# Pooling's linear map multiplied into group a's weights on TensorE

**Trace summary.** The page is one execution under the profiler, slowest core; times in us unless marked ns, Lnnn a source line. Parts: engine busy times, 40 slices in busy tenths (PEclk is TensorE's granted clock), DMA queues, the critical chain, the costliest instruction groups (busy, mean ns, idle before and its releaser), DMA issues.

```text
span 428.1 us, 7386 instructions; the slowest of 8 cores (426.6 to 428.1 us)
## 1 busy us (share of the span) xinstructions
PE 398.0 (93%) x2424; PEld 215.4 (50%) x2424; DVE 241.3 (56%) x415; ACT 182.0 (43%) x323; POOL 117.7 (27%) x157
## 2 busy tenths in 40 slices
PE   0279999999999999999999999999999999999993
PEld 0243745444555665555555555555555555444441
DVE  0252665567889796943323232223367557788885
ACT  0616746887634323333222222221212221677775
POOL 1300640166810863020132221242113223200000
PEclk9997999999999999999999999999999999999999
DMA  7999997749995160085070000049750421497434
GB/s 164 225 289 344 238 161 133 190 56 162 172 158 81 17 85 2 0 113 84 2 96 10 0 2 0 2 47 158 141 198 2 113 83 57 96 309 292 162 160 168
DMA packets 28057, 51.07 MB, mean 119 GB/s; under 512 B 1522, under 2 KB 18290, under 8 KB 28004
## 3 DMA queue, kind: packets, MB, share of 16 engines
q0 software_dynamic: 17744, 18.88, 31.9%
q1 hardware_dynamic: 10132, 31.46, 22.7%
q10 hardware_dynamic: 144, 0.26, 0.2%
HBM read 60.65 MB, written 9.28 MB: 163 GB/s over the span
## 4 chain that ended last, share of the span: by engine, by line
PE 80%; DMA 6%; DVE 5%; POOL 3%; issue 3%; ACT 2%; DVEq 0%; ACTq 0%; POOLq 0%
PE pbk L366 39%; PE pbk L555 12%; PE pbk L517 7%; PE pbk L442 7%; PE pbk L522 7%; DMA w_scale<-w_ada 6%; PE pbk L464 5%; DVE psw L724 2%; DVE apool L733 1%; PE pbk L504 1%; PE pbk L453 1%; POOL psumT L1015 1%; PE pbk L400 1%; PE pbk L420 1%; POOL pfx L1009 1%
## 5 line engine op out<-in xcount | busy, mean ns | idle before, releaser
L1042 POOL TENSOR_TENSOR mergedT<-sma,smb 128x412 bf16<-128x412 bf16 (+1 forms) x40 | 41.9, 1047 | 136.7 <-DVE smb L894 136.7
L891 DVE TENSOR_TENSOR sma<-pbk,sma 128x412 bf16<-128x412 f32 (+1 forms) x40 | 23.5, 587 | 92.7 <-PE pbk L517 91.8
L366 PE MATMUL pbk<-hT,w_ma 128*128 128x412 bf16 (+1 forms) x320 | 62.4, 338 | 0.0
L366 PE MATMUL pbk<-hT,w_mb 128*128 128x412 bf16 (+1 forms) x320 | 62.4, 337 | 0.0
L656 ACT ACTIVATE sma<-pbk 128x412 bf16<-128x412 f32 (+1 forms) x40 | 20.6, 515 | 90.5 <-PE pbk L366 90.3
L555 PE MATMUL pbk<-w_out,mergedT 128*128 128x512 bf16 x256 | 55.4, 379 | 0.0
L366 PEld LDWEIGHTS pbk<-hT,w_ma 128*128 128x128 bf16 x320 | 31.0, 98 | 25.2 <-issue 0.9
L366 PEld LDWEIGHTS pbk<-hT,w_mb 128*128 128x128 bf16 x320 | 31.2, 98 | 24.7
L555 PEld LDWEIGHTS pbk<-w_out,mergedT 128*128 128x128 bf16 x256 | 25.0, 98 | 30.1
L442 PE MATMUL pbk<-hT,w_a 128*128 128x512 bf16 (+1 forms) x160 | 32.7, 357 | 2.3 <-DVE w_a L772 1.2
L517 PE MATMUL pbk<-sga,w_bab 128*128 128x412 bf16 (+1 forms) x160 | 34.4, 337 | 0.0
(11 more groups left out here) (158 smaller groups left out, 536.6 us busy)
## 6 DMA issues: line engine op xcount, KB each, us to landing
xin<-xp SPq DMA_DIRECT2D x8, 512.0 KB, 15.7
xhi<-xp SPq DMA_DIRECT2D x8, 512.0 KB, 17.8
w_f<-w_out SPq DMA_DIRECT2D x2, 2048.0 KB, 10.9
xlo<-xp SPq DMA_DIRECT2D x8, 512.0 KB, 11.4
yp<-xhi SPq DMA_DIRECT2D x8, 512.0 KB, 5.7
yp<-xlo SPq DMA_DIRECT2D x7, 512.0 KB, 2.6
w_scale<-w_ada POOLq DMA_DIRECT2D x2, 1024.0 KB, 21.5
wa_f<-w_in SPq DMA_DIRECT2D x2, 1024.0 KB, 23.9
```

The source lines that it names most:

```text
L366: ins = e.matmul(bk[:, 0:c1 - c0], w[:, k, j * 128:(j + 1) * 128], hT[:, k, c0:c1], start=k == 0, stop=k == 7)
L891: e.tensor_tensor(sma[n % 3][:, 0:w], bk[:, 0:w], sma[n % 3][:, 0:w], ALU.mult).then_inc(s("t1"), up("t1", (i, p)))
L1042: e.tensor_tensor(mergedT[:, i, c0:c1], sma[n][:, 0:c1 - c0], smb[n][:, 0:c1 - c0], ALU.add).then_inc(s("merged"), up("merged", (i, p)))
```

**Timings so far.**

| what | value |
|---|---|
| median of 3 runs | 430.34 us (429.74 to 430.46) |
| profiled execution, its time | 429.63 us |
| its span, slowest core | 428.1 us (cores 426.6 to 428.1) |
| granted TensorE clock, mean of a core | 0.988 to 0.993 |
| TensorE matmul busy | 398.0 us, 93% |
| VectorE, ScalarE, GpSimd busy | 241.3, 182.0, 117.7 us |
| chain that ended last, share of TensorE | 80% |

**Computes.**

```python
h = rmsnorm(x, norm_gain) * (1.0 + scale[:, None]) + shift[:, None]
z = h @ w_in                                  # cut into a, ga, u, v, gb, ma, mb
# mixer A: four groups of 128 channels, windows 2, 4, 8, 16
pooled = trailing_mean(a, window of the group) - a
y = einsum('btgc,gcd->btgd', pooled, pool_w) + pool_b
ya = y * pool_scale * silu(ga)
# mixer B: yb from u, v and gb
merged = sigmoid(ma) * (ya @ w_branch_a) + sigmoid(mb) * (yb @ w_branch_b)
x = x + gate[:, None] * (merged @ w_out)      # then a final rmsnorm
# the last 15 rows of a itself are outputs too (new_pool_prompt, new_pool_sample)
```

**Modification.** The map pool_w of each group is multiplied into group a's weights before they are scaled, so that group a comes out of TensorE already mapped, and pooling acts on the mapped values; pool_scale and 1/window go into group a's eviction. The channel-major weights come by a casting load in two halves (waT) behind the scale weights on the GpSimd queue; the old fp32 load on the SyncE queue is gone, and x tile 4 waits for the first half. Unmapped a is still needed for 32 columns (16 samples, the last 16 tokens): w_a is loaded once more as it is, and the product a,s is moved from in front of v to behind v tile 11. The samples' pooled rows (raw_s, from psumT) are mapped by four small matmuls behind the third u piece. The 20 matmuls behind the ga pieces are gone.

```diff
-    order = [("const", "first"), ("c",), ("W", "scale0"), ("W", "scale1"), ("const", "negh")]
+    order = [("const", "first"), ("c",), ("W", "pw"), ("W", "scale0"), ("W", "scale1"), ("W", "aT", 0), ("W", "aT", 1), ("const", "negh")]
...
-    order += [("a", g, 0, 0) for g in range(4)] + [("wa", 1)]
+    order += [("a", g, 0, 0) for g in range(3)] + [("wa", 1), ("a", 3, 0, 0)]
...
         if b == 0:
-            order += [("const", "load")]
+            order += [("const", "load"), ("W", "a_s")]
+        if b == 2:
+            order += [("a", "s")]
         order += [("W", ("u", "gb", "ga", "ma0")[b])]
     order += [("W", "mb0")]
-    order += [("v", SAMPLE), ("vn", 14), ("tail",), ("vn", 15), ("vn", SAMPLE)]
+    order += [("v", SAMPLE), ("vn", 14), ("tail",), ("vn", 15), ("vn", SAMPLE), ("raw",)]
...
             order += [("u", g, p)] + ([steps.pop(0)] if len(steps) > 6 else [])
+            if (g, p) == (0, 2):
+                order += [("pool s",)]
... TensorE
+            elif stage == "wa":
+                half = at_[0]
+                pe.wait_ge(s("d_pw"), 16)
+                pe.wait_ge(s(f"d_aT{half}"), 16)
+                for i in range(4):
+                    k = 4 * half + i
+                    bk = bank(("wa", k), "waD" if k % 2 == 0 else "waA", k)
+                    for g in range(4):
+                        ins = e.matmul(bk[:, g * 128:(g + 1) * 128], waT[:, half, g, i * 128:(i + 1) * 128], pool_w_bf[:, g, :],
+                                       start=True, stop=True)
+                    ins.then_inc(s("bank"), up("bank", ("wa", k)))
             elif stage == "a" and at_[0] == "s":
-                pe.wait_ge(s("wa_s"), at("wa_s", 1))
-                pe.wait_ge(s("hs17"), at("hs17", 1))
+                pe.wait_ge(s("d_wa_s"), 16)
+                pe.wait_ge(s("hs32"), at("hs32", 1))
...
+            elif stage == "pool s":
+                bk = bank("pool s", "mixed_s", 0)
+                pe.wait_ge(s("raw_s"), at("raw_s", 0))
+                for g in range(4):
+                    ins = e.matmul(bk[:, g * NS:(g + 1) * NS], pool_w_bf[:, g, :], raw_s[:, g, :], start=True, stop=True)
...
                 feature_major(("ga", g, p), "ga", g, p, "sga", (g, p))
-                bk = bank(("pool_w", g, p), "ya", (g, p))
-                pe.wait_ge(s("pooled"), at("pooled", (g, 0)))
-                pe.wait_ge(s("pooled"), at("pooled", (g, 1)))
-                e.matmul(bk[:, 0:c1 - c0], pool_w_bf[:, g, :], apool[:, g, c0:c1], start=True, stop=True).then_inc(
-                    s("bank"), up("bank", ("pool_w", g, p)))
... VectorE (ScalarE alike for the odd k)
                 for k in (4 * half, 4 * half + 2):
-                    e.tensor_scalar(slot_of["a"][:, k, :], wa_f[:, k, :], s1[:, k, 16:17], None, ALU.mult)...
+                    bk = full(("wa", k))
+                    e.tensor_scalar(slot_of["a"][:, k, :], bk[:, :], s1[:, k, 16:17], None, ALU.mult)...
...
+            elif stage == "raw":
+                dve.wait_ge(s("psum"), at("psum", 0))
+                dve.wait_ge(s("aT"), at("aT", 0))
+                for g, w in enumerate(WINDOWS):
+                    ins = e.scalar_tensor_tensor(raw_s[:, g, :], aT[:, g, 0:NS], 1.0 - w, psumT[:, g, :], ALU.mult, ALU.add)
+                ins.then_inc(s("raw_s"), up("raw_s", 0))
...
-                bk = full(("pool_w", g, p))
+                dve.wait_ge(s("pooled"), at("pooled", (g, 1)))
                 dve.wait_ge(s("sga"), at("sga", (g, p)))
-                e.scalar_tensor_tensor(sga[:, g, c0:c1], bk[:, 0:c1 - c0], pb2[:, g:g + 1], sga[:, g, c0:c1], ALU.add, ALU.mult)...
+                e.scalar_tensor_tensor(sga[:, g, c0:c1], apool[:, g, c0:c1], pb2[:, g:g + 1], sga[:, g, c0:c1], ALU.add, ALU.mult)...
... GpSimd's queue
+                if name == "a_s":
+                    pool.wait_ge(s("bank"), at("bank", ("mod", "shift", 0)))
+                    e.dma_start(out=wa_s[:, :, :], in_=w_from["a"]).then_inc(s("d_wa_s"), up("d_wa_s", 0, 16))
+                    continue
... SyncE's queue
+                if t == 4:
+                    sp.wait_ge(s("d_aT0"), 16)
```

More of the change, by code:

```diff
@@ L24 @@
 SAMPLE = 16
-K_SHIFT, K_SCALE, K_NG, K_PB, K_PSC, K_LNG, K_LNB, K_W00, K_INVC, K_ALL = 0, 8, 16, 24, 28, 32, 36, 40, 44, 108
+K_SHIFT, K_SCALE, K_NG, K_PB, K_PSC, K_LNG, K_LNB, K_W00, K_INVC, K_INVW, K_ALL = 0, 8, 16, 24, 28, 32, 36, 40, 44, 108, 112
 NC_MOD, NC_GATE = 17, 17
@@ L82, in _consts @@
         invcw[g] = w / np.minimum(np.arange(16) + 1, w).astype(np.float32)
-    return ident, tril_t, invcw.reshape(1, 64)
+    invw = np.array([[1.0 / w for w in WINDOWS]], np.float32)
+    return ident, tril_t, invcw.reshape(1, 64), invw
 def emit(count):
@@ L103, in emit @@
     w_in = din("w_in", [D, DIN])
-    pw_l = din("pw_l", [128, 512])
-    psc_row = din("psc_row", [1, 512])
+    waT_l = din("waT_l", [128, 2, 4, 512])
+    pw_l = din("pw_l", [128, 4, 128])
     lng_row = din("lng_row", [1, 512])
@@ L172, in emit @@
     pb2 = const("pb2", [128, 4], F32)
-    hs17 = const("hs17", [128, 8, NC_MOD], BF16)
+    pscw = const("pscw", [128, 4], F32)
     s1 = const("s1", [128, 8, NC_MOD], F32)
@@ L181, in emit @@
     eps_t = const("eps_t", [128, 1], F32)
-    beta = const("beta", [128, 4], F32)
     psumT = const("psumT", [128, 4, NS], F32)
@@ L191, in emit @@
     xn_s = sb("xns", [NS, D], BF16, O_RING + 5 * SLOT)
-    wa_f = sb("wa_f", [128, 8, 512], F32, O_C)
-    wa_s = sb("wa_s", [128, 8, 512], BF16, O_RING + 6 * SLOT)
+    hs32 = sb("hs32", [128, 8, 32], BF16, O_TEMP + 6144)
+    raw_s = sb("raw_s", [128, 4, NS], BF16, O_TEMP + 6656)
+    mixed_s = sb("mixed_s", [128, 4, NS], BF16, O_TEMP + 6784)
+    waT = sb("waT", [128, 2, 4, 512], BF16, O_RING + 6 * SLOT)
+    wa_s = sb("wa_s", [128, 8, 512], BF16, O_RING + 3 * SLOT)
     vg = [sb(f"vg{i}", [128, 512], F32, O_TEMP + 8192 + i * 2048) for i in range(3)]
@@ L198, in emit @@
     h_mid = sb("hmid", [128, 8, NS], F32, O_TEMP + 13344)
-    stg_pw = sb("stg_pw", [128, 512], F32, O_UG + 8192)
-    stg_psc = sb("stg_psc", [128, 512], F32, O_UG + 10240)
     stg_sw = sb("stg_sw", [128, 4, 128], F32, O_UG + 12288)
@@ L248, in emit @@
         w_from[name] = w_in_v[:, :, col:col + 512]
-    w_last = {"scale0": ("mod", "scale", 1), "scale1": ("mod", "scale", 1), "shift0": ("mod", "shift", 0),
+    w_last = {"scale0": ("mod", "scale", 1), "scale1": ("mod", "scale", 1), "shift0": ("a", "s"),
               "shift1": ("mod", "shift", 1), "a": ("a", 3, 3), "v": ("v", SAMPLE), "u": ("u", 3, 4), "gb": ("gb", 3, 4), "ga": ("ga", 3, 4),
@@ L259, in emit @@
                (4, 4): [("out", "fg"), ("gated w", 6)], (5, 4): [("gated w", 7)], (6, 4): [("sample",)], (7, 4): [("sample", "fin")]}
-    order = [("const", "first"), ("c",), ("W", "scale0"), ("W", "scale1"), ("const", "negh")]
+    order = [("const", "first"), ("c",), ("W", "pw"), ("W", "scale0"), ("W", "scale1"), ("W", "aT", 0), ("W", "aT", 1), ("const", "negh")]
     for t in (0, 1, 2, 3, SAMPLE):
         order += [("X", t), ("root", t, t + 1), ("xn", t)]
-    order += [("T", 0), ("T", "s"), ("warm", 10, 0), ("E", 0), ("E", "s"), ("mod", "scale", 0), ("mod", "scale", 1), ("wa", 0)]
-    order += [("a", g, 0, 0) for g in range(4)] + [("wa", 1)]
+    order += [("T", 0), ("T", "s"), ("warm", 10, 0), ("E", 0), ("E", "s"), ("mod", "scale", 0), ("mod", "scale", 1), ("wa", 0), ("pscw",)]
+    order += [("a", g, 0, 0) for g in range(3)] + [("wa", 1), ("a", 3, 0, 0)]
     def pair(t):
@@ L273, in emit @@
     order += [("X", 12), ("a", 2, 1, 1), ("T", 2), ("E", 2), ("X", 13)] + pair(12) + [("a", 3, 1, 1), ("X", 14), ("X", 15)]
-    order += pair(14) + [("wa", "s"), ("a", 0, 2), ("a", 1, 2), ("T", 3), ("E", 3), ("a", 2, 2), ("a", 3, 2), ("a", 0, 3), ("a", 1, 3)]
-    order += [("mod", "shift", 0), ("mod", "shift", 1), ("R", 0), ("a", 2, 3), ("a", 3, 3), ("R", "s"), ("R", 1), ("a", "s"), ("R", 2), ("R", 3)]
+    order += pair(14) + [("a", 0, 2), ("a", 1, 2), ("T", 3), ("E", 3), ("a", 2, 2), ("a", 3, 2), ("a", 0, 3), ("a", 1, 3)]
+    order += [("mod", "shift", 0), ("mod", "shift", 1), ("R", 0), ("a", 2, 3), ("a", 3, 3), ("R", "s"), ("R", 1), ("R", 2), ("R", 3), ("hs",)]
     for b in range(4):
@@ L421, in pe_program @@
                 ins.then_inc(s("bank"), up("bank", ("mod", which, half)))
+            elif stage == "wa":
[9 more added lines that the diff above has]
+                    ins.then_inc(s("bank"), up("bank", ("wa", k)))
+                if half:
+                    n_bank[0] += 4
             elif stage == "a" and at_[0] == "s":
                 bk = bank(("a", "s"), "aT", 0)
-                pe.wait_ge(s("wa_s"), at("wa_s", 1))
-                pe.wait_ge(s("hs17"), at("hs17", 1))
+                pe.wait_ge(s("d_wa_s"), 16)
+                pe.wait_ge(s("hs32"), at("hs32", 1))
                 for g in range(4):
                     for k in range(8):
```

(78 more changed lines are left out.)

**Effect.** The edit cost 2.7% of the run time.

The changed kernel takes 441.68 us (median of 4 runs, 441.59 to 443.18) against 430.40 us before in the same comparison: ratio 1.0273, 95% interval 1.0248 to 1.0297, so 11.3 us slower. The profiled execution took 441.75 us; its slowest core is core 1.

The account below looks back on a forecast made before the run. The prediction took TensorE to bound the kernel from the v stage to the end and summed 430.3 - 3.5 - 0.9 + 6 + 3 + 2 + 1.5 = 438.4 us. It predicted 438 us, range 432 to 444.

Parts of the forecast that it names:

- the direction: Whole kernel: slower by over 0.2%, given a chance of 0.87.
- three terms: TensorE's added losses: about 6 us for the w_a load, some 3 us for raw_s, 1.5 us for a lower clock.
- TensorE bounds the kernel, and the pooling product's 3.5 us leave it: From the v stage on TensorE has hardly a gap; twenty pooling products behind the ga pieces go, saving 3.5 us.
- the 0.9 us wait in front of the gate stage: TensorE's 0.9 us wait for VectorE before the gate stage probably goes too.
- A wait of about 6 us for the reload of w_a: Behind v tile 11 TensorE, there near 94.0 us, stands about 6 us for w_a, issued at about 88.3.
- A second wait of some 3 us for psumT: After three u pieces TensorE waits some 3 us for raw_s, which needs psumT.
- the first wait hides part of the second: The first stall moves TensorE's arrival at the raw_s step from 108.3 to 114 us.
- The folds were faster, as said: The folds before raw_s, three seemingly blocked by VectorE's own work, should end near 116.5 us instead of psumT's old 119.0.
- 1.5 us for a lower clock: After standing 6 us TensorE may be granted the lower clock for a while: 1.5 us.
- Some 2 us more in front: Before v, 32 small matmuls and evictions from PSUM add about 2 us.
- The transposed weights did land about when the old ones had: In front, the transposed weights should land about when the old ones did, as the casting queue shares with less.
- If both waits vanished, about 428 us: Strongest opposite case: w_a lands before v tile 11 ends and folds finish in time, giving about 428 us.

**Why the direction was right and three terms were too small.**

The main cause of the 11.3 us is that two waits were put into TensorE's in-order queue, 7.3 and 4.2 us on the slowest core, each followed by matmuls at half clock (2.3 and 1.7 us more). The first wait is for a fresh load of w_a, the second for the samples' pooled rows, which need psumT from GpSimd. With the plain load of w_a issued some 20 us earlier against v's start and the four small matmuls four u pieces later, the rest of the change in place, the kernel took 432.43 us, a ratio of 1.0030 instead of 1.0273.

- **TensorE bounds the kernel, and the pooling product's 3.5 us leave it.** Right. The ga stage lasted 31.4 us before and lasts 27.9 after; the 0.9 us wait in front of the gate stage is gone too.
- **A wait of about 6 us for the reload of w_a.** Right in kind, small in size: 7.3 us on the slowest core, 3.8 to 7.9 by core. The place of the load in the GpSimd queue sets it: issued at 88.9 us, landed after 11.9, wanted at 93.8.
- **A second wait of some 3 us for psumT.** Right in kind: 4.2 us on all cores. The point that the first wait hides part of the second was right: with the load moved up alone the second wait grew to 7.6 us and the kernel took 438.54 us. That the size came out near is in part luck, as both ends of the wait were put some 5 us too early. TensorE was to arrive at 114 us and arrived at 118.8, with the longer first wait, its slow tail and a,s ahead of it; the folds were to end at 116.5 us and ended at 122.3, because they began at 117.9 instead of 111.4. The sum delayed TensorE by the first wait and did not delay the folds, which start behind the last v tile. The folds were faster, as said: 4.3 us from the first to the last instead of 7.7, since VectorE now waits for them instead of running its sums beside them. GpSimd still lost time beside VectorE, a 16-column addition taking 0.66 us against 0.22 when alone, and 2.94 beside the sums before the change. The Trainium skill (GPSIMD Engine Reference, section Specifications) has GpSimd share its SBUF interfaces with VectorE, in contention with instructions of two SBUF inputs; the trace agrees.
- **1.5 us for a lower clock.** This is the term that was most undersized: 2.3 + 1.7 = 4.0 us. There were two waits and each had its own slow stretch; the sum priced one. Filled with idle matmuls, both waits left the clock at 1.00 on all eight cores. The Trainium skill (TensorE: Matmul & The Clock Gate, Part 1) says that "the default state is throttled, and activity releases the throttle"; after the two waits the trace agrees, with 0.50 granted while the first products ran again.
- **Some 2 us more in front.** Too high: in the profiled execution v began at 71.2 to 73.5 us, before at 71.7 to 73.1, and since a,s (1.0 us) had left the front, what was added there cost some 0.8 us. That this is the products and evictions is argued; no run took them out. The transposed weights did land about when the old ones had, the first half at 29.6 us on the slowest core. What the prediction did not see is that the front became uneven: in the profiled executions of four further kernels, with the same front up to 65 us, the slowest core began v at 75.7 to 78.4 us. In the latest of these ScalarE waited 2.8 us for the last x tiles, which are now held until the first half of the transposed weights has landed (x tile 4 issued from 30 us, before from about 7). With the hold left out ScalarE waited for them on no core, but the scale weights landed later and the kernel took 439.60 us, so what the uneven front costs was not measured by itself.
- **If both waits vanished, about 428 us.** No run took both away whole. With the two waits cut from 11.5 to 3.6 us the kernel still took 432.43 us, 1.4 more than before the change in the same comparison. The back, from v's start to the last output product, was 0.4 us longer than before, so the 3.6 us had eaten most of the gain of the removed matmuls; the other 1.0 us is in front, by the estimate that the slowest core of the median execution begins v near 75.5 us instead of 74.5.

The sum on the slowest core closes: from v's first matmul to the last output product +12.3 us = 1.0 (a,s moved behind v's start) + 7.3 + 2.3 + 4.2 + 0.2 (four small matmuls) + 1.7 - 3.5 - 0.9. The forecast of 438 us missed 441.68 by 3.7. Between the two profiled executions the kernel grew by 12.1 us (429.63 to 441.75), where the forecast sum had 8.1: the first wait was short by 1.3, the second by 1.2, the clock by 2.5, the four small matmuls' 0.2 were not in it, and the front was put about 1.2 us too high.

**What to carry to other kernels.**

Work taken off a full engine is worth its busy time only if nothing that replaces it makes that engine stand: 3.5 us of matmuls were saved and 11.5 us of waits put in, by the places of one load and one step in in-order queues. Look for when a new operand is ready by the queue that produces it (the load's issue plus the landing of a like one, the end of the slowest chain behind it) and put the consumer behind that time; both repairs here were moves of a step in the list. Price each wait of a few us on TensorE with the half-clock stretch behind it as well (1.3 to 2.5 us here, after waits of 3.8 to 7.9 us and not in step with them), and expect a second wait in a row to absorb part of what a repair of the first gives back.

**What the runs showed of the hardware.**

- A wait of 4.2 us was enough for a stretch at half clock behind it (granted 0.72 from 122 to 128 us); working idle matmuls in its place kept 1.00. With both waits shortened, a wait of 2.0 us was followed by one on four of the eight cores (0.72 from 116 to 122 us on one of them) and not on the other four.
- In the front DMA was busy all the time either way (share 0.99 to 1.06 between 20 and 31 us), but moved 163 to 178 GB/s by core with the casting queue nearly alone (x tiles held back), and 259 to 274 GB/s before, when the SyncE queue's fp32 loads ran beside it.
- Letting those SyncE loads in freely did not help. In the two kernels without the hold the loads of x tiles 8 to 15 went out from 8 to 10 us, and the products that wait for the scale weights began 4 to 8 us later than before the change. The Trainium skill (DMA: Bandwidth & Descriptors, Queues, rings and completion order) has each DMA engine go round robin between the queue rows that have work, which fits; no run here shows how they shared.
